# Expert phase of a two-layer hybrid model: two row buffers, gather and scatter order, and weight load order

## What was changed

Both layers' expert phases get: two row buffers, both of their own, in place of three; the gather of the third pair (p = 2) ahead of the scatters of tiles 3 to 0; SyncE loads w1 and w3 of expert e, then w2 of expert e - 1; ScalarE waits for the result scatters behind its branches, or inside the branch for more than four extra tiles.

```diff
-PAIRS, XBUF = NE // 2, 3
+PAIRS, XBUF = NE // 2, 2
...
-                fresh = al(f"m{L}_x_fresh", [P, XBUF - 1, D])
-                xg = [*(fresh[:, b, :] for b in range(XBUF - 1)), xn[:, 0, :]]
+                fresh = al(f"m{L}_x_fresh", [P, XBUF, D])
+                xg = [fresh[:, b, :] for b in range(XBUF)]
...
+                def scatter_extras(pool, t, done):
+                    r = rows_of(t)
+                    for k in range(2):
+                        pool.indirect_dma_start(xs[:, :], bass.IndirectOffsetOnAxis(posx[0:r, k, t:t + 1], 0), xn[0:r, t, :], None,
+                                                bounds_check=SLOTS - 1, oob_is_err=False).then_inc(done, 16)
...
-                        for p in range(1, XBUF - 1):
+                        for p in range(1, XBUF):
                             gather(pool, p, xg, s_x)
                         pool.wait_ge(s_posx, 1)
...
-                        for t in reversed(range(tiles)):
-                            for k in range(2):
-                                r = rows_of(t)
-                                pool.indirect_dma_start(xs[:, :], bass.IndirectOffsetOnAxis(posx[0:r, k, t:t + 1], 0), xn[0:r, t, :], None,
-                                                        bounds_check=SLOTS - 1, oob_is_err=False).then_inc(s_sm if t == NT - 1 else s_sc, 16)
+                        if tiles == NT:
+                            scatter_extras(pool, NT - 1, s_sm)
                         pool.wait_ge(s_rows, 1)
-                        pool.wait_ge(s_sc, scattered)
-                        gather(pool, XBUF - 1, xg, s_x)
                         for e in range(NE):
                             p = e // 2 + XBUF
                             if e % 2 == 0 and p < PAIRS:
                                 pool.wait_ge(s_tx, p - XBUF + 1)
                                 gather(pool, p, xg, s_x)
+                            if e == 0:
+                                for t in reversed(range(NT - 1)):
+                                    scatter_extras(pool, t, s_sc)
                             pool.wait_ge(s_yd, e + 1)
...
-                        for e in range(RING, NE):
-                            load_tile(e, e % RING, e - RING)
+                        for e in range(RING, NE + 1):
+                            if e < NE:
+                                sp.wait_ge(s_ab, e - RING + 1)
+                                ring.load_w13(sp, e, e % RING)
+                            if e > RING:
+                                sp.wait_ge(s_y, e - RING)
+                                ring.load_w2(sp, e - 1, (e - 1) % RING)
...
-                        for u in range(2):
-                            act.wait_ge(s_yo[u], stored + 16 * PAIRS)
                         for j in range(AROUND):
                             with act.If(n_extra > j):
                                 act.wait_ge(s_ye[j % 2], 32 * (j // 2 + 1))
                         with act.If(n_extra > AROUND):
+                            for u in range(2):
+                                act.wait_ge(s_yo[u], stored + 16 * PAIRS)
...
+                        for u in range(2):
+                            act.wait_ge(s_yo[u], stored + 16 * PAIRS)
```

## The program it belongs to

```python
def hierarchical_moe(y, w_group, b_group, w_router, b_router, w1, w3, w2):
    ...
    # top group of 4, top 2 of its 8 experts, gates from two softmaxes
    out = jnp.zeros((B * T, D), f32)
    for g in range(MOE_GROUPS):
        a = jnp.einsum('nd,edf->nef', xt, w1[g])
        b = jnp.einsum('nd,edf->nef', xt, w3[g])
        hid = jax.nn.silu(a) * b * gate[:, g, :, None]
        out = out + jnp.einsum('nef,efd->nd', hid, w2[g], preferred_element_type=f32)
    return out.astype(y.dtype).reshape(B, T, D)
```

## Where the time went without the edit

| what | value |
|---|---|
| median time | 1438.93 us |
| profiled execution, its own time | 1447.65 us |
| profiled execution, span | 1445.5 us |
| mean granted TensorE clock | 0.923 |
| PE busy, share | 1190.9 us, 82% |
| PE idle before w1/w3 products, weights awaited (L724) | 43.1 us, 27 times |
| PE idle before turning rows, third gather awaited (L716) | 12.2 us, 2 times |
| DMA in layer 0, 408 to 420, 420 to 432, 432 to 444 us | 54, 334, 196 GB/s |
| DMA in layer 0, 444 to 636 us | 415 to 420 GB/s |
| DMA in layer 1, 1148 to 1160, 1160 to 1172, 1172 to 1184 us | 244, 271, 377 GB/s |
| expert products, layer 0 | 410.3 to about 655 us |
| expert products, layer 1 | 1143.9 to about 1412 us |

### Its profile

One profiled execution on the slowest core, in us unless ns is written; L12 is line 12 of the kernel. 1 busy time (PEld: TensorE's weight loads), 2 busy tenths in 40 slices (PEclk: granted clock), 3 DMA queues, 4 the chain that ended last, 5 costly groups with the idle time before them and its releaser, 6 DMA issues. The chain is left out here.

```text
span 1445.5 us, 16249 instructions
## 1 busy us (share of the span) xinstructions
PE 1190.9 (82%) x6394; PEld 764.2 (53%) x6394; DVE 561.7 (39%) x1062; ACT 270.5 (19%) x510; POOL 215.4 (15%) x264
## 2 busy tenths in 40 slices
PE   6999888779779998772899987978889689977770
PEld 5784566445445555441688863334355445544530
DVE  2401486542321211114468986068153412211114
ACT  3000455421111111002221132200202101110001
POOL 1110120200042121113000002022010322211102
PEclk9999899889879999996799998989999699999995
DMA  7300039536268999975322310000029789999955
GB/s 264 108 15 0 12 98 318 187 145 254 115 249 344 418 418 417 419 326 201 108 73 73 113 63 0 0 0 1 1 84 384 268 337 418 418 417 418 405 201 197
DMA packets 73593, 299.48 MB, mean 207 GB/s; under 512 B 30013, under 2 KB 30525, under 8 KB 47208
## 3 DMA queue, kind: packets, MB, share of 16 engines
q1 hardware_dynamic: 58728, 272.36, 48.8%
q0 software_dynamic: 14464, 25.49, 4.9%
q10 hardware_dynamic: 320, 0.52, 0.2%
HBM read 291.27 MB, written 48.96 MB: 235 GB/s over the span
## 5 line engine op out<-in xcount | busy, mean ns | idle before, releaser
L724 PE MATMUL ps<-m_w,m_xgT 128*64 128x256 f32 x1056 | 250.3, 392 | 47.4 <-DMA m_w<-in_moe_w 43.1
L725 PE MATMUL ps<-m_w,m_xgT 128*64 128x256 f32 x1056 | 251.0, 393 | 0.0
L724 PEld LDWEIGHTS ps<-m_w,m_xgT 128*64 128x64 f32 x1056 | 147.0, 142 | 144.3 <-issue 86.4
L1804 PE MATMUL ps<-yT_c,c_w 128*128 128x264 f32 x640 | 148.0, 396 | 0.6 <-PEq L957 0.6
L725 PEld LDWEIGHTS ps<-m_w,m_xgT 128*64 128x64 f32 x1056 | 147.2, 142 | 0.0
L742 PE MATMUL ps<-m_w,m_hT 128*64 128x512 f32 x264 | 129.1, 612 | 16.9 <-issue 15.5
L1804 PEld LDWEIGHTS ps<-yT_c,c_w 128*128 128x128 f32 x640 | 125.0, 196 | 23.7 <-issue 1.8
L743 PE MATMUL ps<-m_w,m_hT 128*64 128x512 f32 x264 | 130.2, 617 | 0.0
L800 POOL DMA_INDIRECT ys_rows<-rows,m_y_rows x64 | 63.6, 994 | 368.1 <-DVE rows L772 367.5
L768 DVE COPY m_hT<-ps 128x128 f32<-128x128 f32 x66 | 19.2, 291 | 249.2 <-PE ps L734 249.2
L772 DVE COPY rows<-ps 128x512 f32<-128x512 f32 x66 | 45.7, 692 | 146.6 <-PE ps L743 146.6
(11 more groups left out here) (343 smaller groups left out, 1679.5 us busy)
## 6 DMA issues: line engine op xcount, KB each, us to landing
m_w<-in_moe_w SPq DMA_DIRECT2D x198, 1024.0 KB, 24.6
ys_rows<-in_zeros SPq DMA_DIRECT2D x24, 512.0 KB, 23.5
c_w<-in_wc SPq DMA_DIRECT2D x20, 512.0 KB, 3.5
a_w<-in_wa SPq DMA_DIRECT2D x13, 512.0 KB, 5.2
xs_rows<-in_zeros SPq DMA_DIRECT2D x8, 512.0 KB, 7.7
qkT<-in_a_w_out SPq DMA_DIRECT2D x8, 512.0 KB, 23.6
xt_rows<-rows SPq DMA_DIRECT2D x8, 512.0 KB, 3.1
h<-in_x SPq DMA_DIRECT2D x4, 512.0 KB, 5.8
```

The source lines that it names most:

```text
L724: pe.matmul(ps[C, bank, 0:HID], x[:, c, :], w1[r][:, c, :], start=c == 0, stop=c == KC - 1)
L725: last = pe.matmul(ps[UP, bank, 0:HID], x[:, c, :], w3[r][:, c, :], start=c == 0, stop=c == KC - 1)
L1804: last = pe.matmul(ps[:, 2 * s + n, 0:HT], wr[:, j % R, c, :], yT[:, c, n * HT:(n + 1) * HT], start=c == 0, stop=c == KC - 1)
```

## Expected

The weight stream (418 GB/s) was the limit, with a new gather chain of 15.1 us a pair; some 6 us of layer 0's 11.5 and 9 of layer 1's, less 3 or 4, made 12 us: 1427 us, range 1413 to 1441.

## Timing with the edit

The edit cost 1.5% of the run time.

The changed kernel takes 1462.13 us (median of 4 runs, 1459.36 to 1468.06) against 1440.43 us (4 runs) before: the ratio is 1.0153, with a 95% interval of 1.0107 to 1.0198. It is slower, by about 22 us.

The account below looks back on a forecast made before the run.

Parts of the forecast that it names:

- The stream starts earlier: Start of each expert phase: idle weight stream goes, some 7 us at the third gather and about 2 between load groups.
- if the stream were the only limit: Whole kernel: with the weight stream alone limiting, 9 and 2.5 us a layer plus about 2 from ScalarE give 25 us.
- The new wait: Pairs in full flow: the gather lands after 9.2 us, its turn is due after 7.1, so 2.1 us more a pair.
- The price of the half clock: TensorE after the new waits: a clock drop may take back 3 or 4 us in all.
- the way to the other side: Gathers landing after 10.2 us or half-clock stretches: pair 16.1 us, 13 us later a layer, about 1446 us; slower 0.16.
- The end of the phase: Last expert of each layer: w1 and w3 no longer queue behind one w2, 2.5 us a layer gained.
- ScalarE's branches: ScalarE's later wait for the result scatters, around its branches: about 2 us gained in layer 0.
- 6 and 9 us less 3 or 4: Gains expected to come through in layer 0 and layer 1, less what a clock drop takes back; sum given as 12 us.

## Looking back

### Why the prediction was wrong

Forecast was a gain of 12 us; the kernel became 22 us slower, a ratio of 1.0153 (1.0107 to 1.0198).

**The main cause.** Two experts make a pair. With two row buffers, as the change uses them, a pair's gather is issued one pair later, and ahead of it in GpSimd's order stands a result scatter that needs the w2 product made right after the turn of the pair before. This closes a chain, one round of which is one pair: gather of the rows, turn (their transposition on TensorE), w2 product, result copy, result scatter, next gather. TensorE stands 2.0 us in each round (52.6 us in the 26 rounds that were measured, 13 a layer) and runs at half clock for a stretch behind the wait in 15 of them: the mean round grew from 14.6 to 16.0 us. With the gathers issued one pair earlier, and buffers, scatters and loads as in the change, the kernel took 1430.92 us, 0.991 of before. With the two buffers put alone into the kernel before, and each gather one pair later as in the change, it took 1478.84 us, 1.0219 of before.

**The stream starts earlier: right.** The prediction said that some 9 us a layer of idle weight stream would go, as the third gather no longer stands behind the scatters and w1 and w3 no longer wait for a w2. From the first gather to the second result scatter layer 0 went from 38.1 to 28.2 us, and layer 1 from 38.0 to 29.6 us. In a second trace of each kernel layer 1's start was 31.1 us long before and after, so there the gain is not in every execution. With the chain out of the way the whole gain of the stream came: the forecast was 11.5 us a layer if the stream were the only limit, and with the gathers one pair earlier each phase was 11.1 us shorter, in an execution that was the fastest of seven (1421.37 us; their median 1430.92).

**The new wait: right.** A gather landing after 9.2 us against a turn due after 7.1 us was to cost 2.1 us a pair. TensorE's waits in the 26 rounds average 2.0 us, and the gathers landed after 9.1 us in the same stretch.

**The price of the half clock: the step that failed.** The prediction made a pair 15.1 us, 13.0 of work and 2.1 of wait, and allowed 3 or 4 us in all for stretches at half clock. The pairs lasted 16.0 us on average. Less the 13.0 us and its own wait, a pair without a half-clock stretch has 0.1 to 0.2 us left (11 of 26, 14.2 to 15.3 us long), one with such a stretch 1.4 to 1.9 us, once 2.6 (15 of 26, 16.2 us or more). Together that is 27 us where 3 or 4 had been set aside. The prediction had named this as the way to the other side (16.1 us a pair, 1446 us) and given it 0.16; by its own terms, 1427 us and 13 us more in each of two layers, that case comes to 1453 us, so its price was too low as well. That half clock is the reason was tested: with eight unneeded matmuls ahead of each turn from the fourth pair on, where TensorE had stood waiting, the granted clock rose from 0.92 to 1.00 between 450 and 630 us and from 0.93 to 1.00 between 1180 and 1380 us, the mean pair fell from 16.02 to 15.25 us in layer 0 and from 16.07 to 15.50 us in layer 1 (17 us in all, with the time that the added matmuls take still in it), and the kernel took 1439.39 us, 0.9986 of before, where the change alone took 1.0153. The Trainium skill (TensorE: Matmul & The Clock Gate, HAM oscillation — how this bites in real kernels) tells of a kernel whose waits for DMA take TensorE back to the lower clock; the trace here agrees, with 1.06 us for a w2 matmul behind a 2.15 us wait where 0.59 us is usual.

Why it matters here and not before: the kernel before waits too (43.1 us for weights, in 27 waits of 1.6 us on average), but its clock hardly fell. It was granted 0.98 between 450 and 630 us and 1.00 between 1180 and 1380 us, where the changed kernel had 0.92 and 0.93. What makes the difference is not shown: of the waits before, several of 2.0 to 2.3 us left the clock up. In the changed kernel the slow stretch holds the turn and the w2 product, which lie on the chain that issues the next gather, and so lengthens the pair.

**The end of the phase: more than forecast, for another reason.** Each layer was to gain 2.5 us there from the load order. From the 28th of the 32 result scatters to the first gather of the combine phase, the end shrank by 4.5 us in layer 0 and 7.5 us in layer 1, since the products now lag and find all weights landed. That gain is a part of what the pairs had lost. The load order alone, in the kernel before, made 1435.89 us of 1442.44, ratio 0.9942, a gain of the forecast size or a little more, but not at that place: the end lasted 32.9 and 57.1 us against 32.9 and 55.9, and the mean pair 14.09 and 14.15 us against 14.58. TensorE's waits for weights fell from 43.1 to 34.5 us.

**ScalarE's branches: wrong, and small.** They were to give 2 us in layer 0 (the forecast's sum, 6 and 9 us less 3 or 4, reaches its 12 without them). From the last result scatter to the first gather of the combine phase it is 6.75 us in both kernels (656.81 to 663.56, and 665.89 to 672.64 us).

**The sum.** In the traces: start -18.3, end -12.0, pairs +38.1, together +7.8 us (7.9 unrounded), and 4.3 us outside of the phases, which nothing here explains. A second trace of each kernel has +12.1 and 3.8 us. The medians differ by 21.7 us (interval about 15 to 29 us); the part above the 12 to 16 us of the two pairs of traces lies in executions without a trace and stays open. An estimate from these pieces: had the pair been 15.1 us, 26 pairs 0.5 us longer than before and start and end as measured would have made -17 us.

### What to carry to other kernels

Before a buffer is taken away, write down the new round trip (issue, landing, use, result, next issue) and compare it with the time of a round: here a landing time of 9.1 us that was hidden became the larger part of a round of 16.0 us. Price a new TensorE wait as its length plus the half-clock stretch that may follow (2.0 us and, in 15 of 26 rounds, 1.4 to 1.9 us more here), read from the clock of a trace whether it does follow, and ask whether that stretch lies on the chain that the wait is on; if so, it lengthens each round that has it. The number of buffers and the place of the issue are two things: here two buffers suffice, when the gather is issued as soon as its buffer is free rather than a pair later.

### What the runs showed of the hardware that was not expected

In the changed kernel half clock (1.2 GHz) came behind waits of about 2 us. In its layer 0 the five pairs whose wait was 1.09 to 1.67 us lasted 14.2 to 14.9 us, and the eight whose wait was 1.76 to 2.88 us lasted 16.4 to 17.5 us. Layer 1 is less clean: a wait of 1.53 us went with 16.2 us, one of 2.19 us with 15.3 us. And in the kernel before the clock stayed up behind most waits for weights, some of 2.0 to 2.3 us: the length of the wait alone does not decide it.

The wait for the scatters ahead of the third gather in layer 1 was 7.64 us in one execution of the kernel before and 1.95 us in another, and the long one stalls TensorE for over 6 us.

The landing time of a gather hardly changed with the weight traffic queued ahead: 9.2 us before, with weights landing 27.8 us after their issue, and 9.1 us in the changed kernel, with weights landing after 15.2 us (medians, 450 to 640 us).
